# Gate and up projections of an encoder layer: every fourth weight chunk multiplied as whole float32 in place of three products of split halves

## The diff under test

A chunk of FG or FU whose index in the stream is a multiple of four gets no high and no low half. TensorE multiplies the raw chunk as it was loaded, in float32, by a float32 copy of the activations: one matmul for each tile in place of three. The copy, x1t, is written by ScalarE in two halves, each ahead of the high half of the same activations. The high slots are counted without the whole chunks.

```diff
--- before.py
+++ after.py
@@ -218,9 +218,33 @@
     return j < len(BESIDE_NORM) or FIRST["Q", 0, 0] <= j < FIRST["PP", 0, 0] and j % POOL_EVERY == POOL_EVERY - 1
 
 
+def whole(j):
+
+    return FIRST["FG", 0, 0] <= j < FIRST["PP", 0, 0] and WHOLE_STEP[j] in ("FG", "FU") and j % WHOLE_EVERY == 0
+
+
+WHOLE_EVERY = 4
+WHOLE_STEP = {FIRST[_s] + _n: _s[0] for _s in SCHEDULE for _n in range(COUNT[_s])}
+
+
+def hi_count(j):
+
+    return sum(not whole(i) for i in range(j + 1))
+
+
+def hi_slot(j):
+
+    return (hi_count(j) - 1) % HI_SLOTS
+
+
+def hi_owner(j):
+
+    return [i for i in range(j) if not whole(i)][-HI_SLOTS]
+
+
 def lo_count(j, pool):
 
-    return sum(on_pool(i) == pool for i in range(j + 1))
+    return sum(on_pool(i) == pool and not whole(i) for i in range(j + 1))
 
 
 def tiles(ap):
...
@@ -344,6 +368,7 @@
         mt_lo = place("mt_lo", 28 * K, [P, KT, P], F32R)
         x1t_hi = place("x1t_hi", 44 * K, [P, KT, P], F32R)
         x1t_lo = place("x1t_lo", 48 * K, [P, KT, P], F32R)
+        x1t = place("x1t", 176 * K, [P, KT, P])
         gated_a = place("gated_a", 52 * K, [P, D])
         merged = place("merged", 56 * K, [P, D])
         x1 = place("x1", 60 * K, [P, D])
...
@@ -539,10 +565,10 @@
 
             def own_los_until(n):
                 for i in range(made[0], min(n, N_CHUNKS)):
-                    if on_pool(i):
-                        pool.wait_ge(w_hi, i + 1)
+                    if on_pool(i) and not whole(i):
+                        pool.wait_ge(w_hi, hi_count(i))
                         nc.gpsimd.tensor_tensor(w_lo_buf[slot(i)][:], w_raw[slot(i)][:],
-                                                w_hi_buf[i % HI_SLOTS][:].bitcast(F32), ALU.subtract)\
+                                                w_hi_buf[hi_slot(i)][:].bitcast(F32), ALU.subtract)\
                             .then_inc(w_lo_pool, 1)
                 made[0] = max(made[0], n)
 
@@ -598,10 +624,13 @@
 
             def his_until(n):
                 for i in range(made[0], min(n, N_CHUNKS)):
+                    if whole(i):
+                        continue
                     act.wait_ge(raw_in[slot(i)], 16 * slot_loads(i))
 
-                    ge(act, chunk_done, i - HI_SLOTS + 1)
-                    nc.scalar.copy(w_hi_buf[i % HI_SLOTS][:], w_raw[slot(i)][:]).then_inc(w_hi, 1)
+                    if hi_count(i) > HI_SLOTS:
+                        act.wait_ge(chunk_done, hi_owner(i) + 1)
+                    nc.scalar.copy(w_hi_buf[hi_slot(i)][:], w_raw[slot(i)][:]).then_inc(w_hi, 1)
                 made[0] = max(made[0], n)
 
             def square(src, dst, mean, done, width=D):
@@ -714,6 +743,10 @@
                     nc.scalar.activation(gate, gate, ACT.Sigmoid).then_inc(sig_done, 1)
                 elif s in ST_AT:
                     act.wait_ge(st_done, ST_AT[s] + 1)
+                    if kind == "x1T":
+
+                        act.wait_ge(biased, 2 * HEADS)
+                        nc.scalar.copy(x1t[:, 4 * c:4 * c + 4, :], tiles(st_bank(s))).then_inc(x1t_done, 1)
                     nc.scalar.copy(st_dst(s)[0], tiles(st_bank(s))).then_inc(st_his, 1)
                     if s == ("x1T", 1):
                         act.wait_ge(turn_read, TURN["O", 1] + 1)
@@ -753,9 +786,9 @@
 
             def los_until(n):
                 for i in range(made[0], min(n, N_CHUNKS)):
-                    if not on_pool(i):
-                        dve.wait_ge(w_hi, i + 1)
-                        lo_part(w_lo_buf[slot(i)][:], w_raw[slot(i)][:], w_hi_buf[i % HI_SLOTS][:])\
+                    if not on_pool(i) and not whole(i):
+                        dve.wait_ge(w_hi, hi_count(i))
+                        lo_part(w_lo_buf[slot(i)][:], w_raw[slot(i)][:], w_hi_buf[hi_slot(i)][:])\
                             .then_inc(w_lo_dve, 1)
                 made[0] = max(made[0], n)
 
@@ -974,19 +1007,29 @@
 
             def chunk(j, width):
 
-                pe.wait_ge(w_hi, j + 1)
+                pe.wait_ge(w_hi, hi_count(j))
                 if on_pool(j):
                     pe.wait_ge(w_lo_pool, lo_count(j, True))
                 else:
                     pe.wait_ge(w_lo_dve, lo_count(j, False))
                 return [b[:].rearrange("p (k n) -> p k n", n=width)
-                        for b in (w_hi_buf[j % HI_SLOTS], w_lo_buf[slot(j)])]
+                        for b in (w_hi_buf[hi_slot(j)], w_lo_buf[slot(j)])]
 
             def columns(s, out_ap, a_hi, a_lo, width=HALF):
 
                 per = CHUNK // width
                 for q in range(COUNT[s]):
-                    hi, lo = chunk(FIRST[s] + q, width)
+                    j = FIRST[s] + q
+                    if whole(j):
+                        pe.wait_ge(raw_in[slot(j)], 16 * slot_loads(j))
+                        raw = w_raw[slot(j)][:].rearrange("p (k n) -> p k n", n=width)
+                        for i in range(per):
+                            k = per * (COUNT[s] * s[2] + q) + i
+                            pe.wait_ge(x1t_done, k // 4 + 1)
+                            ins = nc.tensor.matmul(out_ap, x1t[:, k, :], raw[:, i, :], start=k == 0, stop=k == KT - 1)
+                        ins.then_inc(chunk_done, 1)
+                        continue
+                    hi, lo = chunk(j, width)
                     for i in range(per):
                         k = per * (COUNT[s] * s[2] + q) + i
                         ins = passes(out_ap, a_hi[:, k, :], a_lo[:, k, :], hi[:, i, :], lo[:, i, :],
@@ -1178,6 +1221,8 @@
                             pe.wait_ge(*((silu_done, c - 1) if kind == "FG" else (gu_done, c - 1)))
                         else:
                             pe.wait_ge(st_los, ST_AT["x1T" if kind == "FG" else "mT", c] + 1)
+                            if kind == "FG":
+                                pe.wait_ge(x1t_done, c + 1)
                     pe.wait_ge(st_los, ST_AT["x1T", s[2]] + 1)
                     columns(s, bank((0 if kind == "FG" else 2) + c % 2, 0, w), x1t_hi, x1t_lo, w)
                 elif kind == "D":
```

More of the change, by code:

```diff
@@ L404, in encoder_layer @@
         x_added, r_sq, r_summed, r_inv = sem("x_added"), sem("r_sq"), sem("r_summed"), sem("r_inv")
+        x1t_done = sem("x1t_done")
         silu_done, gu_done, d_half = sem("silu_done"), sem("gu_done"), sem("d_half")
```

## The program it belongs to

```python
def rmsnorm(x, g):
    xf = x.astype(jnp.float32)
    y = xf * lax.rsqrt(jnp.mean(xf * xf, axis=-1, keepdims=True) + RMS_EPS)
    return (y * g.astype(jnp.float32)).astype(x.dtype)
...
def reference(x, p, g_mix, w_in, ...):
...
        h = rmsnorm(x, g_mix[i])
        u = h @ w_in[i]
...
        y_f = fourier_mix(u_f) @ w_fourier_out[i]
...
        y_a = diff_attention(q, k, v, lam, slopes, g_subln[i], lam_init) @ w_attn_out[i]

        gates = jax.nn.sigmoid(h @ w_branch_gate[i] + b_branch_gate[i]).reshape(b, s, N_BRANCHES, d)
        merged = gates[:, :, 0] * y_f + gates[:, :, 1] * y_a
        x = x + merged @ w_o[i]

        h2 = rmsnorm(x, g_ffn[i])
        x = x + (jax.nn.silu(h2 @ w_ffn_gate[i]) * (h2 @ w_ffn_up[i])) @ w_ffn_down[i]

        h3 = rmsnorm(x, g_ple[i])
        x = x + jax.nn.sigmoid(h3 @ w_ple_gate[i]) * (p[i] @ w_ple_proj[i])
    return rmsnorm(x, g_final)
```

## The kernel as it stood

| what | value |
|---|---|
| time, three runs | 493.35, 493.95, 530.81 us (median 493.95) |
| span of the profiled execution, slowest core | 493.3 us (cores 489.3 to 493.3 us) |
| TensorE matmul busy | 445.1 us, 90% of the span |
| VectorE busy | 341.5 us, 69% |
| ScalarE busy | 270.5 us, 55% |
| GpSimd busy | 122.2 us, 25% |
| high halves of chunks on ScalarE | 148 of 1,050 ns |
| low halves of chunks on VectorE | 119 of 1,614 ns |
| low halves of chunks on GpSimd | 29 of 2,707 ns |
| chain that ended last | TensorE 66%, VectorE 21%, ScalarE 5% |

### Its profile

The page is one execution under the profiler, slowest core; times in us unless marked ns, Lnnn a source line. Parts: engine busy times, 40 slices in busy tenths (PEclk is TensorE's granted clock), DMA queues, the critical chain, the costliest instruction groups (busy, mean ns, idle before and its releaser), DMA issues.

```text
span 493.3 us, 6442 instructions; the slowest of 8 cores (489.3 to 493.3 us)
## 1 busy us (share of the span) xinstructions
PE 445.1 (90%) x2428; PEld 376.4 (76%) x2428; DVE 341.5 (69%) x374; ACT 270.5 (55%) x371; POOL 122.2 (25%) x85
## 2 busy tenths in 40 slices
PE   0599989599979999999999999998779989999993
PEld 0487878377779878988799878996658868878882
DVE  1689499998861365364652445545887999998995
ACT  2776567669522343254341335245657968768573
POOL 1399722514100000030000010003242333424200
PEclk9779999979989999999999999999989999999998
DMA  8950699939801101072010311749989999999941
GB/s 172 336 194 8 189 258 308 333 121 277 270 1 49 44 36 44 2 202 98 1 43 1 86 43 44 209 116 302 323 300 256 307 326 331 333 329 324 329 148 44
DMA packets 25517, 88.01 MB, mean 178 GB/s; under 512 B 3600, under 2 KB 4112, under 8 KB 25488
## 3 DMA queue, kind: packets, MB, share of 16 engines
q1 hardware_dynamic: 25488, 87.60, 57.3%
HBM read 87.07 MB, written 0.52 MB: 178 GB/s over the span
## 4 chain that ended last, share of the span: by engine, by line
PE 66%; DVE 21%; ACT 5%; issue 4%; DMA 2%; SPq 0%; POOL 0%; POOLq 0%; ACTq 0%; DVEq 0%
PE banks L972 57%; DVE w_lo L752 14%; PE banks L998 4%; ACT w_hi L604 3%; PE banks L1132 2%; DMA x_tile<-in_x_dram 2%; PE banks L1107 1%; PE banks L1110 1%; DVE h_lo L752 1%; DVE b L825 1%; DVE x_tile L765 1%; DVE probs L867 0%; DVE gu L943 0%; ACT q L664 0%; DVE k L773 0%
## 5 line engine op out<-in xcount | busy, mean ns | idle before, releaser
L752 DVE TENSOR_TENSOR w_lo<-w_raw,w_hi 128x1024 fp32r<-128x1024 f32 x119 | 186.9, 1614 | 16.2 <-ACT w_hi L604 15.7
L604 ACT CAST w_hi<-w_raw 128x1024 fp32r<-128x1024 f32 x148 | 148.1, 1050 | 18.4 <-PE banks L972 16.1
L544 POOL TENSOR_TENSOR w_lo<-w_raw,w_hi 128x1024 fp32r<-128x1024 f32 x29 | 78.5, 2707 | 154.9 <-ACT w_hi L604 154.7
L972 PE MATMUL banks<-w_hi,h_hi 128*128 128x256 f32 (+1 forms) x304 | 93.7, 308 | 1.2 <-DVE k L773 1.2
L972 PE MATMUL banks<-w_lo,h_hi 128*128 128x256 f32 (+1 forms) x304 | 92.6, 305 | 0.0
L972 PE MATMUL banks<-w_hi,h_lo 128*128 128x256 f32 (+1 forms) x304 | 92.5, 304 | 0.0
L972 PEld LDWEIGHTS banks<-w_hi,h_hi 128*128 128x128 f32 x304 | 59.4, 195 | 3.8 <-DVE k L773 1.7
L972 PEld LDWEIGHTS banks<-w_lo,h_hi 128*128 128x128 f32 x304 | 59.5, 196 | 2.0
L972 PEld LDWEIGHTS banks<-w_hi,h_lo 128*128 128x128 f32 x304 | 59.3, 195 | 2.1
L972 PE MATMUL banks<-h_hi,w_hi 128*128 128x512 f32 x128 | 51.9, 406 | 1.9 <-DVE h_lo L752 1.4
L972 PE MATMUL banks<-h_hi,w_lo 128*128 128x512 f32 x128 | 50.9, 398 | 0.0
(11 more groups left out here) (188 smaller groups left out, 766.8 us busy)
## 6 DMA issues: line engine op xcount, KB each, us to landing
w_raw<-in_stream_dram SPq DMA_DIRECT2D x148, 512.0 KB, 9.2
x_tile<-in_x_dram SPq DMA_DIRECT2D x8, 512.0 KB, 13.5
gain_mix<-in_g_mix_dram SPq DMA_DIRECT2D x1, 512.0 KB, 8.4
pos_raw<-const_pos_dram SPq DMA_DIRECT2D x1, 512.0 KB, 14.2
distance<-const_distance_dram SPq DMA_DIRECT2D x1, 512.0 KB, 4.6
gate_f<-in_b_branch_gate_dram SPq DMA_DIRECT2D x1, 512.0 KB, 6.9
gate_a<-in_b_branch_gate_dram SPq DMA_DIRECT2D x1, 512.0 KB, 7.8
x_own<-in_x_dram SPq DMA_DIRECT2D x1, 512.0 KB, 5.2
```

The lines of the kernel that those rows point to most:

```text
L544: nc.gpsimd.tensor_tensor(w_lo_buf[slot(i)][:], w_raw[slot(i)][:], w_hi_buf[i % HI_SLOTS][:].bitcast(F32), ALU.subtract)\
L604: nc.scalar.copy(w_hi_buf[i % HI_SLOTS][:], w_raw[slot(i)][:]).then_inc(w_hi, 1)
L752: return nc.vector.tensor_tensor(dst, src, hi.bitcast(F32), ALU.subtract)
L972: ins = nc.tensor.matmul(out_ap, a, b, start=first and q == 0, stop=last and q == 2)
```

## Expected

The prediction took TensorE to bound the feed-forward stretch and summed 493.5 + 5.0 (whole products) + 0.6 (extra copy) - 3.5 (waits) = 495.6 us. It forecast 495.5 us, between 491 and 501.

## On the chip

About level: a run takes 0.19% less time than it did.

The changed kernel took 493.25 us (median), beside 494.73 us for the kernel before: a ratio of 0.9981, with a 95% interval of 0.9973 to 0.9989, so 0.5 to 1.3 us faster. The medians are over all timed executions, while the ratio compares only the undisturbed ones of both kernels. By the 2% measure the time is the same; the change is small, but clear of noise, and on the side that was not forecast.

A forecast was written before the change was run, and what follows sets the result against it.

The forecast's parts named there:

- its three terms: Feed-forward stretch: +5.0 us for whole float32 products, +0.6 us for ScalarE's new activation copy, -3.5 us for waits coming back.
- The price of a whole product: TensorE, feed-forward: one whole float32 matmul replaces three, 0.91 us wide, 0.48 us narrow; adds 5.0 us, all on the path.
- TensorE bounds the stage: Feed-forward stretch of 98.3 us: TensorE has 93 us of work, about 5 us are waits.
- The waits that came back: Feed-forward: of about 5 us TensorE waits, mostly for VectorE's low halves, perhaps 3.5 us come back.
- The extra copy of the activations: ScalarE's new copy, 0.59 us, ahead of the first high half TensorE waits for: 0.6 us more; the second copy hidden.
- The strongest way to a faster kernel: Feed-forward: all 5.3 us of waits vanish and a whole product costs only 0.80 us, giving 491.4 us.

## Review

### Why the prediction was wrong

The main cause of the measured gain: leaving out the high and low half of the first whole chunk (number 72) let GpSimd make the low half of chunk 74 earlier, and it no longer ran beside VectorE's first product xg, which the transposes and the whole feed-forward stage wait for. That product fell from 1.65 to 0.79 us in the mean of the cores, and the stretch from its start to the first copy of the transposed activations from 2.40 to 1.54 us. With this one chunk split again the stretch took 2.67 us. In the feed-forward stage itself price and relief nearly cancel: 100.36 us in place of 100.01.

Point by point:

- **The step that failed is the one that was not in the sum: what the change does ahead of its own stage.** Halves are made up to six chunks ahead, so the first whole chunk frees work during the output projection. The prediction counted the relief only from the first gate matmul on, and put nothing for the part in front, where 0.86 us were gained. With its three terms at their measured sizes, +0.6 for the extra copy, +4.1 for the price and -4.3 for the waits, the sum is still on the slower side, as was forecast; only the missing term turns it. The trace of the kernel before had a sign of it: its two xg instructions took 0.95 to 1.42 us in the mean of a core, where one takes 0.69 us.
- **The price of a whole product was set too high; this is a mis-sized term.** The prediction took four passes of 0.228 us, the pace of separate matmuls, and so 0.91 us for 512 columns and 0.48 us for 256; the sum was 5.0 us. The chain showed 0.86 and 0.43 us, which gives 20 x (0.86 - 0.688) + 4 x (0.43 - 0.36) = 3.7 us, or 3.9 us with the 0.227 us per split matmul of long pieces. With three split matmuls put back in place of each whole product, the stage was 4.1 us shorter on the two cores where TensorE never waited, and 3.6 us in the mean of all cores, some of which then waited for loads. At the full granted clock 0.86 us are four times 0.215 us, a little less than four separate matmuls; why, no run shows. The Trainium skill's page FP8 and Floating Point Precision, section Matmul Precision, says that true float32 takes four passes through the array; the 0.86 us fit that, at 3.8 times the 0.227 us of one split matmul.
- **That TensorE bounds the stage and pays the price in full was right.** In the changed kernel its chain has no break longer than 0.01 us from 371.70 to 469.59 us.
- **The waits that came back were put too low, and they were not only relief.** The prediction counted about 5 us of waits and gave 3.5 us back because VectorE was relieved. From its first matmul on the stage took 98.60 us before, and TensorE's own work in it is 94.3 us, so there were 4.3 us of waits, and all of them went. (The prediction's 93 us of work on a somewhat shorter stretch left out four transposes of the activations, 0.44 us, that also lie in it.) But with the halves still made and waited for, and only the price added, the stage was just 0.9 us longer than in the changed kernel (101.28 us), so 3.4 of the 4.3 us of waits went without any relief: a TensorE that is slower itself gives the same helpers more time. Relief and price were added in the prediction as if each had its own waits; they share them. With the relief alone the stage took 96.76 us.
- **The extra copy of the activations was right.** The first matmul of the stage stood 1.41 us behind ScalarE's first copy before and 2.00 us after: 0.59 us, where 0.6 was forecast.

The sum with the measured terms: +0.6 (copy) + 4.1 (price) - 4.3 (waits) - 0.86 (xg) = -0.5 us, beside a measured -0.5 to -1.3 us. What remains of the middle, 0.4 us, no stage explains; the cores enter this part 4 to 5 us apart in one execution, and the means over eight cores of single profiled executions do not settle it. What made chunk 74's high half earlier is seen in the trace: before, ScalarE sat idle ahead of it, waiting for TensorE to release a slot, and after it hardly did. That this comes of counting the high slots without whole chunks is read from the program; no run changed the counting alone.

The strongest way to a faster kernel that the prediction named, all waits gone and a whole product at 0.80 us, gave 491.4 us: the waits did go, the product stayed at 0.86 us.

### What to carry to other kernels

When a change takes work from helpers that run ahead, read the stage in front of it too: the first piece of work that goes away lies there, and it can move another engine's work out of the way of an instruction on the chain. Do not add a price on the bottleneck to a relief of its helpers as if they were independent: a bottleneck that slows down fills its own waits first, and the relief then pays only for what is left (0.9 us here, of 4.3). A whole float32 product costs 0.86 us against 0.688 us for three split ones, so it pays only as long as TensorE waits for the splitting.

### What the runs showed of the hardware

A VectorE instruction with both operands in SBUF that begins during a GpSimd subtraction that reads SBUF gets almost nothing done until GpSimd is through. On 24 of 24 cores of three kernels (the kernel before, the one with all halves still made, the one with the first chunk split again) xg began during one, ended 0.54 to 0.56 us behind GpSimd's end, and took 1.05 to 2.16 us instead of 0.69 us. In the changed kernel all 190 low halves that VectorE began during one of GpSimd's ended 1.08 or 1.09 us behind GpSimd's end, where one that met no GpSimd instruction took 1.22 us. So VectorE's busy time contains such waits: its low halves of the feed-forward stage took 1.67 us in the mean before. The addition that comes just before xg, with one operand in PSUM, began during the same GpSimd instruction and took 0.69 us (364.89 us on core 0 of the kernel before). The Trainium skill's page SBUF — State Buffer, section SBUF: two separate sides, describes an exclusive lock of a shared pair of ports for VectorE instructions with two SBUF inputs against GpSimd instructions that read SBUF, and says that the one that starts first holds the pair for its whole instruction while the other is blocked; the traces agree where VectorE comes second.

A whole float32 product of 128 x 128 by 128 x 512 shows as two weight loads and two matmul records, with a pace of 0.43 us per record.
